# Router logits and bonus sums with weights of 64 columns instead of 128

## The chip, the core and the metric

The kernel runs on one core of a Trainium2 chip. The time is the device time of the whole program in microseconds (us); the figure that counts is the median of several executions. One further execution was profiled, and every row of a trace shown here comes from it. Engines are named as the profile names them: PE is TensorE's matmul stream, PEld its weight loads, DVE is VectorE, ACT is ScalarE, POOL is GpSimd, SP is SyncE.

## The reference: what is computed

A decoder trunk of two layers over 512 tokens of width 1024, all in float32. Layer 0 mixes tokens with a forgetting attention, layer 1 with an RWKV-7 recurrence; both also attend to 256 memory tokens. Each layer ends in a mixture of 64 experts, of which every token takes 6. Two small products matter here:

```python
# in every layer, on the 512 tokens after the first layer norm; w_router is 1024 x 64
scores = jax.nn.sigmoid((x2 @ w_router).astype(jnp.float32))
_, idx = lax.top_k(scores + router_bias.astype(jnp.float32), TOP_K)
...
# in layer 1, for each of 12 heads of 64: one sum per token and head
y = split_heads(y, N_TOK_HEADS) + jnp.sum(rh * kh * r_k, axis=-1, keepdims=True) * vh
```

## The kernel before

Everything is written by hand for five engines: each engine has its own list of instructions, in the order of the code, and waits on semaphores. A *phase* is a block with one such list per engine; it ends in a barrier of all engines. There is no scheduler, so the order of the work is the order of the lines.

**Matmuls.** In the program `pe.matmul(out, a, b)` loads `a` as weights (one column for each row of `out`) and streams the columns of `b`. Each float32 matmul of the program leaves two weight loads and two matmuls in the trace, called records below. A shape like `128*64` in a row is rows times columns of the weights that an instruction uses, `128x64` what streams.

**Output projection and router logits** (`output_projection`, one phase in each layer). The tokens are taken in four tiles of 128. PE multiplies the mixed heads with the output weights (L1823 in layer 0, L1764 in layer 1), DVE adds the residual and normalizes (L1851, then L1012 to L1022), PE transposes the normalized tile into two PSUM banks (`tiles.turn`, L1045, eight records), ACT copies both banks to `XT` (L1055; for the last tile DVE copies the second bank, L1064), and PE makes the 64 logits of each token (`logits(t)`, L1803): eight matmuls that accumulate over the width, `XT`'s 128 tokens as weights and 64 columns of `router` streaming. The list on PE is `logits(0)`, then `turn(1)`, `logits(1)`, `turn(2)`, `logits(2)`, `turn(3)`, `logits(3)`, where `turn(t)` waits for the normalized tile and `logits(t)` for the copies. The next phase (`routed_experts_tables`) begins after the barrier: ACT and DVE turn logits into routing tables while PE computes the shared expert (L374), and SP loads the weights of the third pair of experts once the ranking is known (L531). The loop over experts follows (L669, L704), and streams each expert's weights from HBM.

**RWKV inputs** (`rwkv_inputs`, layer 1). PE makes 22 blocks of 128 features for all 512 tokens, 16 records each (L2101). Between them it does small extras, once for each of six pairs of heads `i`: squares (L2057), transposes of the values (L2063), low-rank products (L2050, L2051), the diagonal blocks (L2085), and `bonuses(i)` (L2069): four matmuls, one for each tile of tokens, with 128 tokens as weights and two columns streaming (one for each head of the pair). DVE reads all 48 columns of bonuses at the end of the phase (L2281).

**Forms that the kernel has elsewhere.** In `rwkv_chunks`, `z` (L2591) and `u` (L2604) write their 128 output rows as two halves of 64, one after the other for each head:

```python
for h in range(NH):
    for half in (UPPER, LOWER):
        last = pe.matmul(slot(h)[half, :], W[c % 2][:, h, half], Z[:, h, :], start=True, stop=True)
```

Of the kernel before, what the change touches and what calls it, by code (L numbers as in the profile page):

```python
# [10 lines left out]
P = 128  # L11
# [3 lines left out]
KD = D // P  # L15
DEPTH = 2
HD = 64
NH = 12
# [4 lines left out]
E = 64  # L23
# [502 lines left out]
def load_expert(K, sp, L, e, slot, a, m, third=None):  # L526

    name = ("w_exp_gate", "w_exp_up", "w_exp_down")[m]
    src = K.in_[name].rearrange("l e r c -> (l e) r c")[bass.ds(L * E + e, 1)]
    src = src.rearrange("e (p k) f -> p (e k f)", p=P)  # L530
    sp.dma_start(third[m][a] if slot == 2 else K.W[:, slot, a, m, :], src).then_inc((K.w_gate, K.w_up, K.w_dn)[m][slot], 16)  # L531
# [1236 lines left out]
def output_projection(K, L, w_out, shared, tiles_ready=0):  # L1768

    nc, B, X = K.nc, K.banks, K.X  # L1770
    with Phase(nc) as scope:
        ln = LayerNorm(K, scope, f"ln1_{L}", K.in_["ln1_g"][L:L + 1, :], K.in_["ln1_b"][L:L + 1, :], K.W[:, 1, 1, 2, :])
        router = K.W[:, 1, 1, 1, 0:KD * E].rearrange("p (k e) -> p k e", k=KD)
        tiles = TileTurner(K, scope, f"outp_tiles{L}", [B[0], B[1]] * NT)
        places = [(slot, a, m) for slot in range(2) for m in range(3) for a in range(2) if (slot, a, m) not in LAST_PLACES]
        later = [place for place in places if place in w_out.places]
        free = [place for place in places if place not in later]
        router_loaded = scope.sem(f"outp{L}_router_loaded")
        made, added = (scope.sem(f"outp{L}_{n}") for n in ("made", "added"))
        with nc.Block() as block:  # L1780
            @block.sync
            def _(sp):
                ln.load(sp)
                sp.dma_start(router, K.in_["w_router"][L].rearrange("(p k) e -> p k e", k=KD)).then_inc(router_loaded, 16)
                shared.load(sp)
                for slot, a, m in free:
                    load_expert(K, sp, L, 2 * slot + a, slot, a, m)
                if later:
                    sp.wait_ge(made, 2 * (NT - tiles_ready))
                for slot, a, m in later:  # L1790
                    load_expert(K, sp, L, 2 * slot + a, slot, a, m)
                for t in range(NT):
                    sp.wait_ge(ln.done, 2 * t + 2)
                    sp.dma_start(K.x_rows[t * P:(t + 1) * P, :], X[:, t, :]).then_inc(K.x_stored, 16)

            @block.tensor
            def _(pe):
                def logits(t):
                    tiles.await_tile(pe, t)
                    if t == 0:  # L1800
                        pe.wait_ge(router_loaded, 16)
                    for k in range(KD):
                        pe.matmul(B[2][:, t * E:(t + 1) * E], K.XT[:, k, t * P:(t + 1) * P], router[:, k, :],  # L1803
                                  start=(k == 0), stop=(k == KD - 1))

                if tiles_ready:
                    for t in range(tiles_ready, NT):
                        for n in range(2):
                            for k in w_out.ORDER:
                                last = w_out.product(pe, t, n, k)  # L1810
                            last.then_inc(made, 1)
                        if t == 2:
                            tiles.turn(pe, ln, 0)
                    pe.wait_ge(added, 3)
                else:
                    pe.wait_ge(w_out.loaded, 16)
                    for t in range(NT):
                        for n in range(2):
                            i = 2 * t + n
                            if i >= 4:  # L1820
                                pe.wait_ge(added, i - 3)
                            for k in range(KD):
                                last = pe.matmul(B[4 + i % 4][:], K.XT[:, k, t * P:(t + 1) * P], w_out.part(k, n),  # L1823
                                                 start=(k == 0), stop=(k == KD - 1))
                            last.then_inc(made, 1)
                        if t == 2:
                            tiles.turn(pe, ln, 0)
                logits(0)
                for t in range(1, NT):
                    tiles.turn(pe, ln, t)  # L1830
                    logits(t)

            @block.scalar
            def _(act):
                for t in range(NT):
                    ln.root(act, t)
                    if t == NT - 2:
                        tiles.copy(act, 0)
                for t in range(1, NT):
                    tiles.copy(act, t)  # L1840

            @block.vector
            def _(dve):
                for t in range(NT):
                    for n in range(2):
                        i = 2 * t + n
                        if t >= tiles_ready:
                            dve.wait_ge(made, i + 1 - 2 * tiles_ready)
                        xs = X[:, t, n * 512:(n + 1) * 512]
                        bank = B[w_out.BANKS[i] if tiles_ready else 4 + i % 4]  # L1850
                        dve.scalar_tensor_tensor(xs, xs, ALPHA, bank[:], ALU.mult, ALU.add).then_inc(added, 1)  # L1851
                    dve.wait_ge(added, 2 * t + 2)
                    ln.normalize(dve, X[:, t, :], t)
                tiles.copy_last(dve)
# [119 lines left out]
def rwkv_inputs(K, R, j, weights, qmT, solvers, sems):  # L1974
# [3 lines left out]
    nc, B = K.nc, K.banks  # L1978
    with ExitStack() as scope:
        def sb(name, shape, dt=F32):  # L1980
            return scope.enter_context(nc.sbuf_tensor(f"rin_{name}", shape, dt))
# [10 lines left out]
        rk = [sb(f"rk{s}", [P, T]) for s in range(2)]  # L1992
# [6 lines left out]
        r, k, v, ew, ea, sq = tiles[0:3], tiles[3:6], tiles[6:8], tiles[8:10], tiles[10:12], R.sq[:, 0, :]  # L1999
# [14 lines left out]
        def base(i):  # L2014
            return 2 + 6 * (i // 2) + i % 2

        def main(i):
            return B[5 + i % 3]
# [7 lines left out]
        with nc.Block() as block:  # L2026
# [14 lines left out]
            def _(pe):  # L2041
# [24 lines left out]
                def bonuses(i):  # L2066
                    pe.wait_ge(rkd, i + 1)
                    for t in range(NT):
                        last = pe.matmul(B[0][:, t * NH + 2 * i:t * NH + 2 * i + 2], rk[i % 2][:, t * P:(t + 1) * P],  # L2069
                                         K.heads[:].rearrange("p (a b) -> p a b", a=2)[:, :, 0], start=True, stop=True)  # L2070
                    last.then_inc(bonus, 1)

                def diagonal(i):
# [16 lines left out]
                for i in range(TILES):  # L2090
                    b = base(i)
                    for at, what in ((b, linear), (b + 3, squares), (b + 5, turn_v), (b + 6, bonuses), (b + 8, diagonal)):
                        extras.setdefault(min(at, n_tiles - 1), []).append((what, i))
                pe.wait_ge(small, 16 * 8)
                pe.transpose(B[0][:, 0:N_VEC], weights.rows, K.ident[0:N_VEC, 0:N_VEC]).then_inc(vec_t, 1)
                for i in range(n_tiles):
# [3 lines left out]
                    for kb in range(KD):  # L2100
                        last = pe.matmul(main(i)[:], wc[i % WBUFS][:, kb, :], K.XT[:, kb, :],  # L2101
                                         start=(kb == 0), stop=(kb == KD - 1))
# [878 lines left out]
```

## Time and profile before

| | us |
|---|---|
| Median of 3 executions | 2028.06 (2027.58 to 2029.84) |
| The profiled execution, its own time | 2031.24 |
| Its span, first to last instruction | 2029.5 |
| PE busy in it | 1826.0 (90%) |
| PEld busy | 1133.4 (56%) |
| DVE busy | 803.3 (40%) |
| ACT busy | 377.4 (19%) |
| POOL busy | 375.8 (19%) |

The mean granted clock of TensorE over the span is 0.963 of full speed. Busy means that an instruction of the engine was under way; a matmul counts until its result has left the array, so PE can be busy while it could take more work. The span is 1.7 us shorter than the execution's own time, and that execution is 3.2 us above the median of the others.

### The profile page before, as it was taken

Reading aid. Unit: us, or ns where it says so; the run is one execution under the profiler, and the core shown is the slowest. Engines: PE = TensorE matmul, PEld = TensorE weight load, DVE = VectorE, ACT = ScalarE, POOL = GpSimd, SP = SyncE. Lnnn points to the kernel's source line nnn. Section 1 sums busy time; section 2 is a strip of 40 time slices with the busy share of each in tenths; the row PEclk is TensorE's granted clock in tenths of the full one; section 3 lists DMA queues with packets and bytes.
Section 4 is the critical chain, followed back from the end, with each engine's and each line's share of the span. In section 5 each row is a group of like instructions: output and inputs, shape, how many; then the busy total and the mean of one; then the engine's idle time right before and its main releaser. Section 6 shows DMA issues by size and latency. Waiting matters only on the chain. (4 is left out here: it accounts for less than half of the span.)

```text
span 2029.5 us, 34924 instructions
## 1 busy us (share of the span) xinstructions
PE 1826.0 (90%) x12000; PEld 1133.4 (56%) x12001; DVE 803.3 (40%) x2164; ACT 377.4 (19%) x866; POOL 375.8 (19%) x499
## 2 busy tenths in 40 slices
PE   9999999889999989888999679898888999997787
PEld 7888435456665646444444348755455666664443
DVE  4222753632333323226267753424632333332226
ACT  2112731011111111020244432110011111110010
POOL 8442000011111111110015642100011111111110
PEclk9999999999999999999999769898999999999999
DMA  6220133599999999996222210107599999999987
GB/s 229 83 84 21 74 153 152 213 418 405 421 420 421 420 421 421 421 365 247 73 62 73 48 35 3 50 35 285 212 419 378 422 422 423 421 423 423 423 366 293
DMA packets 144050, 541.71 MB, mean 267 GB/s; under 512 B 30902, under 2 KB 68370, under 8 KB 94174
## 3 DMA queue, kind: packets, MB, share of 16 engines
q1 hardware_dynamic: 122654, 490.20, 60.3%
q0 software_dynamic: 21312, 50.37, 6.3%
q8 instruction: 56, 0.92, 0.2%
q14 instruction: 28, 0.23, 0.0%
HBM read 521.58 MB, written 46.14 MB: 280 GB/s over the span
## 5 line engine op out<-in xcount | busy, mean ns | idle before, releaser
L669 PE MATMUL bank<-W,XT 128*64 128x256 f32 x2880 | 332.0, 388 | 50.4 <-issue 18.9
L669 PEld LDWEIGHTS bank<-W,XT 128*64 128x64 f32 x2880 | 234.8, 140 | 159.4 <-issue 42.3
L704 PE MATMUL bank<-W,ht 128*64 128x512 f32 x720 | 169.4, 612 | 14.1 <-DMA W<-in_w_exp_down_dram 7.9
L2101 PE MATMUL bank<-XT,room 128*128 128x512 f32 x352 | 156.5, 599 | 0.0
L680 DVE TENSOR_TENSOR sig<-sig,bank 128x256 f32<-128x256 f32 x72 | 30.4, 422 | 271.5 <-ACT sig L676 271.5
L682 DVE TENSOR_TENSOR h<-sig,bank 128x256 f32<-128x256 f32 x72 | 30.4, 422 | 216.0 <-PE bank L669 216.0
L722 POOL DMA_INDIRECT y_rows<-y,row x36 | 36.8, 1022 | 425.6 <-DVE y L715 425.6
L722 POOL DMA_INDIRECT y_rows<-XT,row x36 | 36.4, 1011 | 415.1 <-DVE XT L715 415.1
L2101 PEld LDWEIGHTS bank<-XT,room 128*128 128x128 f32 x352 | 66.4, 192 | 83.7 <-issue 83.3
L704 PEld LDWEIGHTS bank<-W,ht 128*64 128x64 f32 x720 | 55.9, 140 | 91.7 <-issue 82.3
L655 ACT ACTIVATE XT<-bank 128x512 f32<-128x512 f32 x74 | 44.2, 597 | 336.4 <-PE bank L647 336.4
L669 PE MATMUL bank<-third_high,XT 128*64 128x256 f32 x864 | 98.7, 380 | 7.7 <-DMA third_high<-in_w_exp_up_dram 7.7
L704 PE MATMUL bank<-third_high,ht 128*64 128x512 f32 x432 | 98.7, 597 | 7.4 <-DMA third_high<-in_w_exp_down_dram 4.6
L669 PE MATMUL bank<-room,XT 128*64 128x256 f32 x864 | 98.6, 380 | 6.7 <-DMA room<-in_w_exp_gate_dram 6.7
L676 ACT ACTIVATE sig<-bank 128x256 f32<-128x256 f32 x72 | 27.7, 384 | 387.3 <-PE bank L669 387.3
L669 PEld LDWEIGHTS bank<-room,XT 128*64 128x64 f32 x864 | 70.4, 137 | 42.3 <-DMA room<-in_w_exp_gate_dram 11.7
L669 PEld LDWEIGHTS bank<-third_high,XT 128*64 128x64 f32 x864 | 70.3, 137 | 31.9 <-DMA third_high<-in_w_exp_up_dram 10.4
L657 DVE COPY XT<-bank 128x512 f32<-128x512 f32 x74 | 51.2, 692 | 48.2 <-PE bank L647 48.2
L704 PEld LDWEIGHTS bank<-third_high,ht 128*64 128x64 f32 x432 | 32.9, 136 | 51.7 <-issue 46.3
L941 PE MATMUL bank<-W,third_high 128*128 128x512 f32 x128 | 56.6, 596 | 2.4 <-DMA W<-y_rows 2.4
L1764 PE MATMUL bank<-W,XT 128*128 128x512 f32 x128 | 57.2, 597 | 1.7 <-PEq L88 1.7
L1823 PE MATMUL bank<-w_out,XT 128*128 128x512 f32 x128 | 55.3, 593 | 1.5 <-PEq L88 1.5
(459 smaller groups left out, 2793.5 us busy)
## 6 DMA issues: line engine op xcount, KB each, us to landing
W<-in_w_exp_gate_dram SPq DMA_DIRECT2D x88, 1024.0 KB, 25.1
W<-in_w_exp_up_dram SPq DMA_DIRECT2D x88, 1024.0 KB, 27.0
W<-in_w_exp_down_dram SPq DMA_DIRECT2D x88, 1024.0 KB, 27.1
room<-in_w_exp_gate_dram SPq DMA_DIRECT2D x40, 1024.0 KB, 22.1
third_high<-in_w_exp_up_dram SPq DMA_DIRECT2D x40, 1024.0 KB, 23.6
third_high<-in_w_exp_down_dram SPq DMA_DIRECT2D x40, 1024.0 KB, 24.2
W<-y_rows SPq DMA_DIRECT2D x8, 2048.0 KB, 14.3
room<-in_rwkv_w_in_dram SPq DMA_DIRECT2D x22, 512.0 KB, 4.1
```

The source lines that it names most:

```text
L655: eng.activation(dst, B[0][:], ACT.Copy).then_inc(xt_a, 1)
L657: eng.tensor_copy(dst, B[1][:]).then_inc(xt_d, 1)
L669: last = pe.matmul((gate, up)[m][64 * a:64 * a + 64, :], xt[s][:, k, 64 * a:64 * a + 64], weights(w, a, m)[:, k * FE:(k + 1) * FE], start= ...
L676: act.activation(sig[:], gate, ACT.Sigmoid).then_inc(sigmoid_done, 1)
L680: step(dve.tensor_tensor(sig[:], sig[:], gate, ALU.mult))
L682: dve.tensor_tensor(h[:], sig[:], up, ALU.mult).then_inc(hidden_done, 1)
L704: last = pe.matmul(B[5 + half][64 * a:64 * a + 64, :], ht[:, j, 64 * a:64 * a + 64], weights(w, a, 2)[:, at:at + 512], start=(j == 0), sto ...
L722: pool.indirect_dma_start(out=K.y_rows, out_offset=bass.IndirectOffsetOnAxis(ap=row[s][:], axis=0), in_=y[s], in_offset=None, bounds_check ...
L941: last = pe.matmul(B[2 * t + half][:], self.diagonal[:, t, j, :], self.rows[:, t, BY_VECTOR + j, half * 512:(half + 1) * 512], start=False ...
L1764: return pe.matmul(self.K.banks[self.BANKS[2 * t + n]][:], self.K.XT[:, k, t * P:(t + 1) * P], self.part(k, n), start=(k == self.ORDER[0]) ...
L1823: last = pe.matmul(B[4 + i % 4][:], K.XT[:, k, t * P:(t + 1) * P], w_out.part(k, n), start=(k == 0), stop=(k == KD - 1))
L2101: last = pe.matmul(main(i)[:], wc[i % WBUFS][:, kb, :], K.XT[:, kb, :], start=(kb == 0), stop=(kb == KD - 1))
```

## The change

Both small products split the 128 token rows of each matmul into two halves of 64. Each half has its own matmul, with 64 columns of weights, and writes 64 of the output's 128 rows. The streamed operand, the accumulation over the width, the banks and the waits stay.

```diff
@@ logits(t), in output_projection
                     for k in range(KD):
-                        pe.matmul(B[2][:, t * E:(t + 1) * E], K.XT[:, k, t * P:(t + 1) * P], router[:, k, :],
-                                  start=(k == 0), stop=(k == KD - 1))
+                        for rows in (slice(0, P // 2), slice(P // 2, P)):
+                            pe.matmul(B[2][rows, t * E:(t + 1) * E], K.XT[:, k, t * P + rows.start:t * P + rows.stop], router[:, k, :],
+                                      start=(k == 0), stop=(k == KD - 1))
@@ bonuses(i), in rwkv_inputs
                     for t in range(NT):
-                        last = pe.matmul(B[0][:, t * NH + 2 * i:t * NH + 2 * i + 2], rk[i % 2][:, t * P:(t + 1) * P],
-                                         K.heads[:].rearrange("p (a b) -> p a b", a=2)[:, :, 0], start=True, stop=True)
+                        for rows in (slice(0, P // 2), slice(P // 2, P)):
+                            last = pe.matmul(B[0][rows, t * NH + 2 * i:t * NH + 2 * i + 2], rk[i % 2][:, t * P + rows.start:t * P + rows.stop],
+                                             K.heads[:].rearrange("p (a b) -> p a b", a=2)[:, :, 0], start=True, stop=True)
                     last.then_inc(bonus, 1)
```

In PE's list of the output projection of layer 0 the logits stand like this before (out and in by name, then rows x columns of the result, then how many matmuls of the program):

```order
L1823 MATMUL bank<-w_out,XT 128x512 x16
L1803 MATMUL bank<-W,XT 128x64 x8
L1045 MATMUL bank<-ident,X 128x128 x8
L1803 MATMUL bank<-W,XT 128x64 x8
L1045 MATMUL bank<-ident,X 128x128 x8
```

And like this after the change, where the lines below the edit are numbered one higher:

```order
L1824 MATMUL bank<-w_out,XT 128x512 x16
L1804 MATMUL bank<-W,XT 64x64 x16
L1045 MATMUL bank<-ident,X 128x128 x8
L1804 MATMUL bank<-W,XT 64x64 x16
L1045 MATMUL bank<-ident,X 128x128 x8
```

Nothing changes its place: each group of eight matmuls becomes one of sixteen with half as many result rows. The same holds for the bonuses, four matmuls of 128x2 before and eight of 64x2 after, and no other engine's list differs.

## Rows read from the trace of the kernel before

**Rows 1.** The page: busy time, share of the span and instructions of each engine.

```profile
PE 1826.0 (90%) x12000; PEld 1133.4 (56%) x12001; DVE 803.3 (40%) x2164; ACT 377.4 (19%) x866; POOL 375.8 (19%) x499
```

**Rows 2.** PE's timeline, layer 0: start, length, line, names, shapes, records [idle before].

```profile
337.73 1.02 PE L1823 MATMUL bank<-w_out,XT 128*128 128x512 f32 x2
338.58 1.89 PE L1803 MATMUL bank<-W,XT 128*128 128x64 f32 x16
340.31 1.10 PE L1045 MATMUL bank<-ident,X 128*128 128x128 f32 x8
342.39 2.00 PE L1803 MATMUL bank<-W,XT 128*128 128x64 f32 x16 [0.98 <-ACT XT L1055]
344.22 1.09 PE L1045 MATMUL bank<-ident,X 128*128 128x128 f32 x8
...
347.88 1.09 PE L1045 MATMUL bank<-ident,X 128*128 128x128 f32 x8
349.85 1.97 PE L1803 MATMUL bank<-W,XT 128*128 128x64 f32 x16 [0.88 <-DVE XT L1064]
352.57 1.00 PE L374 MATMUL bank<-XT,w_shg 128*128 128x512 f32 x1 [0.76 <-PEq L88]
```

**Rows 3.** DVE's timeline, layer 0: the last tile's normalization ends.

```profile
342.53 1.28 DVE L1022 SCALAR_TENSOR_TENSOR X<-X,ln_mv,W 128x1024 f32<-128x1024 f32 x1
```

**Rows 4.** PE's timeline, the same phase in layer 1.

```profile
1405.45 2.00 PE L1803 MATMUL bank<-W,XT 128*128 128x64 f32 x16 [0.98 <-ACT XT L1055]
...
1409.75 3.68 PE L1803 MATMUL bank<-W,XT 128*128 128x64 f32 x16 [0.69 <-ACT XT L1055]
1413.22 1.91 PE L1045 MATMUL bank<-ident,X 128*128 128x128 f32 x8
1416.01 3.64 PE L1803 MATMUL bank<-W,XT 128*128 128x64 f32 x16 [0.88 <-DVE XT L1064]
```

**Rows 5.** Stretches: length, busy us of five engines (instructions), PEclk, DMA share, GB/s.

```profile
338.58:351.82 13.24, 10.65 (x89) 9.97 (x87) 5.51 (x8) 2.95 (x6) 0.00 (x0) 1.00 0.10 40
1407.50:1419.65 12.15, 10.59 (x48) 9.63 (x47) 0.69 (x1) 1.79 (x3) 0.00 (x0) 0.50 0.99 386
1430.00:1440.00 10.00, 8.92 (x49) 4.11 (x48) 7.60 (x20) 0.88 (x2) 0.00 (x0) 1.00 0.10 41
1460.00:1470.00 10.00, 8.44 (x62) 6.25 (x64) 3.29 (x16) 0.38 (x1) 1.01 (x1) 0.83 1.00 390
```

**Rows 6.** SP's timeline, layer 1: the third pair of experts is asked for.

```profile
1439.77 1.47 SPq L531 DMA_DIRECT2D room<-in_w_exp_gate_dram  x2
```

**Rows 7.** PE's timeline: `u`, halves of 64, and what follows, at full clock.

```profile
1220.32 1.62 PE L2604 MATMUL bank<-room,W 128*64 128x64 f32 x48
1221.87 0.95 PE L2554 MATMUL bank<-XT,W 32*32 32x32 f32 x48
```

**Rows 8.** PE's timeline: `z`, halves of 64, at half clock.

```profile
1215.72 2.83 PE L2591 MATMUL bank<-W,rck_A 128*64 128x64 f32 x48
```

**Rows 9.** PE's timeline: from weights of 128 columns to weights of 64.

```profile
1338.39 0.59 PE L1764 MATMUL bank<-W,XT 128*128 128x512 f32 x1
1338.91 0.33 PE L2674 MATMUL bank<-room,W 128*64 128x128 f32 x2
```

**Rows 10.** PE's timeline: eight transposes right behind weights of 64 columns.

```profile
417.53 1.16 PE L647 MATMUL bank<-ident,first_x 128*128 128x128 f32 x8
```

**Rows 11.** PE's timeline: bonuses of the first two pairs, and what follows each.

```profile
1028.86 0.95 PE L2069 MATMUL bank<-heads,rin_rk 128*128 128x2 f32 x8
1029.66 0.31 PE L2063 MATMUL bank<-ident,W 128*128 128x128 f32 x1
...
1038.26 0.95 PE L2069 MATMUL bank<-heads,rin_rk 128*128 128x2 f32 x8
1039.14 0.69 PE L2050 MATMUL bank<-room 64*128 64x512 f32 x1
```

**Rows 12.** PE's timeline, end of the inputs' phase: the last diagonal waits.

```profile
1142.44 2.08 PE L2085 MATMUL bank<-W 64*128 64x128 f32 x16 [2.17 <-POOL W L2120]
```

## The prediction, made before the changed kernel ran

> **What bounds the kernel now.** I read the page first: PE is busy 90% of the span [rows 1], so the question is whether PE's work in the two edited places stands on the path to the end, and how long the new form takes there. The page's list of costly lines shows neither product near the top, so I went to PE's timeline around each.
>
> In the output projection of layer 0 the four groups of logits stand in a chain without slack [rows 2]: 16 records of logits, transposes right behind them at 340.31 and 344.22, then 0.98 us in which PE waits for ACT's copy, then the next logits. `turn(2)` can't start before `logits(1)` is through, since they share PE's list, and `logits(2)` needs the copies of `turn(2)`. After the last logits PE has nothing left in this phase, and the next begins at 352.57, 0.75 us after their end at 351.82. Its first step, the routing, reads the logits, so the phase ends with them. DVE is not late: the last tile's normalization ends at 343.81 [rows 3], and `turn(3)` starts at 347.88 [rows 2].
>
> In layer 1 the list is the same, but the granted clock differs [rows 5]: full for the whole stretch in layer 0, and one half, 1.2 GHz, from 1407.50 to 1419.65 in layer 1. The last two groups of logits take 3.68 and 3.64 us there instead of 2.00 and 1.97 [rows 2, 4]. From the second logits to the end of the last it is 1419.65 - 1405.45 = 14.20 us against 351.82 - 342.39 = 9.43 us in layer 0; half clock costs 4.8 us there.
>
> What an earlier end is worth depends on what follows. The expert loop runs with the DMA engines full (share 1.00 in 1460:1470), and such a stream gives nothing back unless it starts earlier. It does: its first request, the third pair of experts, is made at 1439.77, after the ranking [rows 6], and in the ten microseconds before it the DMA engines are nearly idle (0.10) [rows 5]. All later requests wait for experts that are done. So I let a shift of the logits pass to the end one for one.
>
> **The price of the new form.** No row of the edited lines shows it, but `u` has the same form: weights of 64 columns, halves in turn, 64 columns streaming, float32. Its 48 records take 1.62 us at full clock [rows 7], 34 ns each; the logits now take 1.73 us from start to the transposes for 16 records, 108 ns each [rows 2]. A tile's 32 records therefore cost 32/48 x 1.62 = 1.08 us. At half clock `z`, the same form again, takes 2.83 us for 48 [rows 8], so 1.89 us for 32.
>
> Against this stands the change of form. The steps of the last two L1823 records are 0.43 us apart (1.02 us for two, each 0.59) [rows 2]; from such a record to weights of 64 columns it is 1338.91 - 1338.39 = 0.52 us [rows 9]. So entering costs 0.09 us where PE doesn't wait anyway. Leaving shows in the transposes: eight take 1.16 us behind weights of 64 columns [rows 10] and 1.09 us now [rows 2], so 0.07 us more. These rows are the two bounds of a visit: nothing if a wait hides it, 0.16 us if nothing does.
>
> One rule speaks against the whole change. The Trainium skill, "TensorE: Matmul & The Clock Gate", section "Wait — 56ns, not 53.3ns?", says that with hardware decode off the sequencer spends about 62 ns on each matmul, which binds when the array's own work is shorter. By it 32 records take 1.98 us, an estimate, and the logits gain nothing. The 48 records in 1.62 us [rows 7] disagree: 34 ns each. I go by the row, here for the very form that is introduced.
>
> **The sum.**
> - Layer 0, first logits: 1.73 us to the transposes now [rows 2]; then 0.09 + 1.08 + 0.07 = 1.24; gain 0.49.
> - Second and third, which start out of a wait: 344.22 - 342.39 = 1.83 now [rows 2]; then 1.08 + 0.07 = 1.15; gain 0.68 each.
> - Last, nothing behind it: 1.97 now, 1.08 to 1.15 then; gain 0.85. Layer 0: 2.7 us.
> - Layer 1, first two: as in layer 0, 0.49 + 0.68 (the second takes 2.00 in both [rows 2, 4]).
> - Third, at half clock: 1413.22 - 1409.75 = 3.47 now [rows 4]; then 1.89 + 0.14 = 2.03; gain 1.44.
> - Last: 3.64 now, 1.89 to 1.95 then; gain 1.7. Layer 1: 4.3 us.
> - Bonuses: 8 records become 16, 16/48 x 1.62 = 0.54 us. Pairs one and three are followed by transposes: 1029.66 - 1028.86 = 0.80 now [rows 11]; then 0.09 + 0.54 + 0.07 = 0.70; gain 0.1 each. Pairs two and four are followed by products with 64 rows of weights, so a change of form is paid already: 0.88 now, 0.63 then; gain 0.2 each. Only two columns stream here, which no row with halves has; shorter streams don't make the records longer, and 0.2 us more or less per pair bounds it. Pairs five and six gain nothing: behind them PE waits 2.17 us for POOL [rows 12], which waits for DVE and not for these sums. Together 0.6 us.
>
> Total 2.7 + 4.3 + 0.6 = 7.6 us, made against the profiled execution: 2031.24 - 7.6 = 2023.6. That execution is 3.2 us above the median, and the half clock in layer 1, worth 4.8 us, may be part of this. If the median's executions have full clock there, layer 1 gains 2.7 and the total is 6.0. I take 7.0, between: 2028.06 - 7.0 = **2021.1 us**. Two notes on cover: DVE's last normalization keeps 347.88 - 343.81 = 4.1 us before `turn(3)`; the three logits ahead of it shorten by 1.9, so it doesn't become late. The stores of the tokens and the loads of weights stand on SP's queue behind semaphores of other engines, none of which this change delays.
>
> **The rivals.**
> - *The clock stays full in layer 1 (0.14).* The list of layer 0 holds full clock through 13.24 us of the same work [rows 5], so layer 1's fall is not inherent, and denser work with shorter pauses between could avoid it. Then 4.8 us come back as well, less the 1.6 us that were counted as gain at half clock: 7.6 + 3.2 = 10.8; against the median at most that, 2017.3.
> - *The clock falls in layer 0 too (0.10).* What speaks for it: half clock came in layer 1 after pauses of 0.7 to 1.0 us between short groups of records [rows 4], and the groups get shorter while the pauses stay. With the new form the stretch from the second logits on would be 9.43 - 2.2 = 7.2 us at full clock and 14.20 - 3.8 = 10.4 us as in layer 1, so 3.2 us are lost: 2024.3.
> - *The gain is given back (0.09).* If the stream of expert weights, not the routing, set the start of the expert loop, only the bonuses' 0.6 us would remain: 2027.5. The idle DMA engines before 1439.77 [rows 5, 6] speak against it.
> - *Records cost their issue, not their columns (0.05).* Place: the logits and four bonuses. If the 108 ns per record are a fixed price, twice as many records cost 1.73 us more per tile: 8 x 1.73 + 4 x 0.80 = 17 us, 2045. It decides from 54 ns per record upwards, where 32 records take the 1.73 us of now; halves that ran one after another, not side by side, would stand about there and make no difference. Rows 7, at 34 ns, speak against it [rows 7]. The sequencer's 62 ns of the page quoted above, just over that point, would end near 2031, an estimate.
>
> **How the numbers follow.** The forecast has 0.62, its own range 2019 to 2023 (6.0 to 7.6 us, with an executions' spread of about 1 us on either side). About 0.2%, 4.1 us, can be told from no change, so faster means below 2024.0. The forecast is faster in nearly all of it, the full clock always, the fall in layer 0 in half of its cases; giving back counts as the same, the issue price as slower: faster 0.78, same 0.17, slower 0.05. The range leaves out the issue price, the giving back and the edges of the clock cases: 2017.0 to 2025.3.
>
> **What the changed profile would show.** Logits of 32 records with 128*64 weights, about 1.1 us each at full clock, and the next L1045 at 1.1 to 1.2 us behind their start; the shared expert's first matmul in layer 0 2.7 us earlier than 352.57; the request for the third pair in layer 1 earlier by 7 to 8 us, and the end by the same. Bonuses of 16 records in under 0.8 us. The prediction fails if the records stand 50 ns or more apart, if the granted clock in either output projection is another than in rows 5, or if the expert loop ends no earlier by what the routing gained.

## The result and the profile after

The changed kernel takes 2015.95 us (median of 7 executions, 2009.70 to 2021.02), beside 2029.84 us for the kernel before on the same chip (7 executions, 2024.97 to 2036.68). The ratio is 0.9932, with a 95% interval of 0.9915 to 0.9948: 13.9 us less, about twice the 7.0 that were forecast, and 1 us below the range. The sign was right, the size wrong. The spread is also wider than the three executions of the prediction suggested: single executions of either kernel lie up to 7 us from their median.

The profiled execution after the change took 2021.02 us, 10.2 less than the one before. The page's busy line of the changed kernel answers to [rows 1]:

```profile
PE 1816.4 (90%) x12176; PEld 1117.3 (55%) x12177; DVE 802.9 (40%) x2164; ACT 377.2 (19%) x866; POOL 375.4 (19%) x499
```

PE has 176 records more and 9.6 us less busy time. PE's timeline of the output projection of layer 0 after the change answers to [rows 2]:

```profile
338.47 1.15 PE L1804 MATMUL bank<-W,XT 128*64 128x64 f32 x32
339.56 1.16 PE L1045 MATMUL bank<-ident,X 128*128 128x128 f32 x8
342.18 1.15 PE L1804 MATMUL bank<-W,XT 128*64 128x64 f32 x32 [1.47 <-ACT XT L1055]
343.26 1.16 PE L1045 MATMUL bank<-ident,X 128*128 128x128 f32 x8
345.15 1.15 PE L1804 MATMUL bank<-W,XT 128*64 128x64 f32 x32 [0.73 <-ACT XT L1055]
346.24 1.16 PE L1045 MATMUL bank<-ident,X 128*128 128x128 f32 x8
348.27 1.15 PE L1804 MATMUL bank<-W,XT 128*64 128x64 f32 x32 [0.88 <-DVE XT L1064]
350.18 2.81 PE L374 MATMUL bank<-XT,w_shg 128*128 128x512 f32 x6 [0.76 <-PEq L88]
```

Each group of logits has 32 records and takes 1.08 to 1.09 us to the transposes, as worked out from `u`. From the first logits to the shared expert (L374) it is now 11.71 us, before 352.57 - 338.58 = 13.99 [rows 2]: 2.28 us gained, not 2.7. The reader sees where the rest stayed: the second logits wait 1.47 us for ACT, before 0.98 [rows 2]. ACT's timeline of the changed kernel, same stretch:

```profile
340.86 0.29 ACT L1026 ACTIVATE ln_mv<-ln_mv 128x1 f32<-128x1 f32 x1 [13.35 <-DVE ln_mv L1014]
341.06 1.06 ACT L1055 ACTIVATE XT<-bank 128x512 f32<-128x512 f32 x2
```

and of the kernel before:

```profile
341.07 0.29 ACT L1026 ACTIVATE ln_mv<-ln_mv 128x1 f32<-128x1 f32 x1 [13.36 <-DVE ln_mv L1014]
341.27 1.07 ACT L1055 ACTIVATE XT<-bank 128x512 f32<-128x512 f32 x2
```

ACT's list has the last tile's root (L1026) ahead of the second tile's copies, and the root waits for DVE. So these copies start 2.59 us after the first logits now and 2.69 before, however early the transposes are through. Of the first logits' 0.49 us only 0.10 arrive.

The changed kernel's windows over this phase, in layer 0 and then in layer 1, answer to [rows 5] (length, busy us of five engines with their instructions, PEclk, DMA share, GB/s):

```profile
338.47:350.04 11.57, 7.87 (x153) 6.99 (x152) 5.51 (x8) 2.95 (x6) 0.00 (x0) 1.00 0.12 47
1398.00:1410.40 12.40, 8.95 (x155) 7.18 (x153) 5.51 (x8) 2.95 (x6) 0.00 (x0) 1.00 0.82 330
```

The granted clock is full in both layers, where layer 1 had half before [rows 5]. The stage takes 11.85 us there instead of 18.91. The request for the third pair of experts, in the changed kernel's timeline of SP's queue, answers to [rows 6]:

```profile
1430.14 1.48 SPq L531 DMA_DIRECT2D room<-in_w_exp_gate_dram  x2
```

It comes 9.6 us earlier than at 1439.77, and the span ends 10.2 us earlier. The bonuses in the changed kernel, PE's timeline, answer to [rows 11]:

```profile
1031.46 0.63 PE L2071 MATMUL bank<-heads,rin_rk 128*64 128x2 f32 x16
1032.03 0.66 PE L2064 MATMUL bank<-ident,W 128*128 128x128 f32 x4
...
1040.74 0.63 PE L2071 MATMUL bank<-heads,rin_rk 128*64 128x2 f32 x16
1041.30 0.69 PE L2051 MATMUL bank<-room 64*128 64x512 f32 x1
```

A pair takes 0.57 and 0.56 us to what follows, before 0.80 and 0.88: 0.2 and 0.3 us gained where 0.1 and 0.2 were forecast.

So the two stages gain 2.3 us and, with the clock, 7.1 in this pair of profiles. But how often does layer 1 fall to half clock, and does that make 13.9 us of medians?

### The profile page after: what moved, and what is told of

It is laid out like the page before. It is cut to its first block and busy times, and to the rows that moved or that the text cites. A ratio compares the mean times of both kernels' runs of the same rounds, so it can differ in the third digit from the quotient of the medians.

```text
span 2019.3 us, 35276 instructions
## 1 busy us (share of the span) xinstructions
PE 1816.4 (90%) x12176; PEld 1117.3 (55%) x12177; DVE 802.9 (40%) x2164; ACT 377.2 (19%) x866; POOL 375.4 (19%) x499
```

## The experiments

Two theories stood at the start. The first: the gain beyond the stages' own is half clock in layer 1's output projection, which whole weights mostly fall into and split ones avoid. The second: it lies in the expert loops. Beside them stood the rival of the prediction, that a record has a price of its own.

All medians below stand beside the kernel before on the same chip. The gain in us is one minus the ratio, times the median of before.

**Logits alone, bonuses alone.** Of the diff shown, the first hunk alone or the second alone.

> The logits are split, the bonuses are as before. If the bonuses gain the 0.6 us of the forecast, this kernel stands within 1 us of the full change, some 13 us under before. If the excess over the forecast came from the bonuses, it gains no more than 7 us. In the trace the 32 records of a tile's logits take 1.15 us at full clock in both layers.

> The bonuses are split, the logits are as before. Forecast: 0.6 us less than before, no difference that a measurement tells. If the bonuses carry part of the excess, 5 us or more less. Pairs one and three: 0.10 us less from their start to the next product, pairs two and four 0.2 us less. The profile also shows once more how the old logits stand with the clock in both layers: where half clock is granted, 3.4 to 3.7 us for 16 records.

Logits alone: 2018.88 us against 2028.56, ratio 0.9955 (0.9937 to 0.9972), a gain of 9.1 us (5.7 to 12.8). Bonuses alone: 2024.75, ratio 0.9982 (0.9967 to 0.9998), 3.7 us (0.4 to 6.7). The bonuses' own stage loses about 0.6 us, as forecast: from its first squares (L2057) to the next phase's first matmul (L1601) it is 141.7 or 141.8 us in all eleven profiles with whole bonuses and 141.2 on average in the seven with split ones. So most of what their run seems to have gained is not in the work that was edited.

**One half after the other.** All eight products of one half, then all of the other, where the change alternates between them; the bonuses are whole.

```diff
-                    for k in range(KD):
-                        for rows in (slice(0, P // 2), slice(P // 2, P)):
+                    for rows in (slice(0, P // 2), slice(P // 2, P)):
+                        for k in range(KD):
```

> Each tile's logits are still split, but all eight matmuls of the first half come before all eight of the second, so that two halves never alternate. If the form gains because two halves of the array work side by side, a half alone goes at about 58 ns a record and a tile's 32 records take 1.9 us instead of 1.15: no gain against before, or up to 1 us lost, apart from what the clock does. If it gains because a record with 64 columns of weights is short by itself (34 ns), 1.15 us as in the changed kernel, and 10 us or more less.

It takes 2026.64 us, ratio 0.9994 (0.9978 to 1.0010), a gain of 1.2 us (-2.0 to 4.5). PE's timeline of that kernel, layer 0:

```profile
338.69 1.90 PE L1804 MATMUL bank<-W,XT 128*64 128x64 f32 x32
340.52 1.16 PE L1045 MATMUL bank<-ident,X 128*128 128x128 f32 x8
342.41 1.90 PE L1804 MATMUL bank<-W,XT 128*64 128x64 f32 x32 [0.73 <-ACT XT L1055]
```

The same 32 records with the same weights take 1.83 us to the transposes, 57 ns each, instead of 34, and the stage keeps its length (13.92 us). So what shortens the group is that neighbouring records write different halves and run side by side; with half the columns alone, twice as many records at 57 ns cost as much as sixteen at 108 did [rows 2]. In this kernel neighbouring records also accumulate into the same rows, which is not separated here; the old bonuses accumulate nothing, and their records took 100 ns each all the same [rows 11]. The Trainium skill, "TensorEngine Tiling (Array Packing)", section "Key Properties", says that different tiles of the array can load weights and multiply in parallel; these two runs agree, with 34 and 57 ns.

**PE kept busy in the pauses.** Two products into a bank that nobody reads, after each turned tile, on the kernel before.

```diff
                 for t in range(1, NT):
                     tiles.turn(pe, ln, t)
+                    for _ in range(2):
+                        pe.matmul(B[7 if tiles_ready else 3][:, 0:NT * E], K.ident[:],
+                                  K.rank[:].rearrange("p t e -> p (t e)"), start=True, stop=True)
                     logits(t)
```

> Before, with two extra products of 128x256 in float32 into an unread bank behind each tile's transposes, where PE waits about 1 us for the copies; the logits stay whole. They cost PE 0.85 us in a wait of 0.98 us, so at most 0.2 us of delay for each of three tiles in two layers. If half clock in the output projection is what the old kernel loses beyond its records, the clock stays full there and the gain is up to 4.8 us in each layer in which it would have fallen: 3 to 9 us less than before. If the clock has no part in it, 0 to 1 us more than before.

2029.81 us, ratio 1.0001 (0.9988 to 1.0013); the stage keeps 13.99 and 14.14 us, at full clock. Filling the pauses costs nothing and gains nothing. Since the plain kernel mostly has full clock there too (below), this run can't say that the filling kept it.

**One layer alone, and the change again.** The logits split where `L == 0` alone, or where `L == 1` alone, with whole bonuses; then the change unaltered.

```diff
-                        for rows in (slice(0, P // 2), slice(P // 2, P)):
+                        for rows in (slice(0, P // 2), slice(P // 2, P)) if L == 0 else (slice(0, P),):
```

> The changed kernel once more, unaltered, beside more executions of before. The stages of the traces give 2.3 us for each layer's logits and about 0.6 us for the bonuses, 5.2 us in all. If what lies above this in the first comparison (13.9 us) is the spread of executions, this run lands between 5 and 10 us less than before; if the change has a further effect, such as shorter stretches at half clock later, 12 us or more less again.

> Logits split in layer 0 alone, bonuses as before. By the stages 2.3 us less, from the first logits to the shared expert 11.7 us in layer 0 and 14.1 us in layer 1 (18.9 where half clock comes). If an effect beyond the stage belongs to layer 0, such as the routing and the expert loop behind it, 5 us or more less.

> Logits split in layer 1 alone, bonuses as before. By the stages 2.3 us less, 14.0 us in layer 0 and 11.8 us in layer 1. If executions of before often have half clock in layer 1's output projection, as the profiled one did, and the split avoids it, up to 7 us less; if an effect beyond the stage belongs to layer 1, the same.

The change again: 2016.31 us against 2028.35, ratio 0.9933 (0.9909 to 0.9957), 13.6 us. Layer 0 alone: 2023.27, ratio 0.9969 (0.9955 to 0.9984), 6.3 us. Layer 1 alone: 2025.37, ratio 0.9979 (0.9964 to 0.9994), 4.3 us. With the bonuses' 3.7 the parts add up to the whole, and each lies above its stage, which lost 2.3, 2.3 and 0.6. No profile of any kernel here has half clock in layer 0's output projection, so the first theory explains nothing there.

**The list in another order.** On top of the change, PE turns tile `t` before the logits of tile `t - 1`, and ACT copies the second tile ahead of the last root.

```diff
-                logits(0)
                 for t in range(1, NT):
                     tiles.turn(pe, ln, t)
-                    logits(t)
+                    logits(t - 1)
+                logits(NT - 1)
...
                     if t == NT - 2:
                         tiles.copy(act, 0)
-                for t in range(1, NT):
+                        tiles.copy(act, 1)
+                for t in range(2, NT):
```

> The full change, and PE turns tile t before it makes the logits of tile t-1, while ACT copies the second tile before it takes the last tile's root. The wait for the copies (0.7 to 1.5 us, three times a layer) then lies under logits. In layer 0 the last tile's normalization ends at 343.6 in the changed kernel; 1.2 us of transposes, 1.9 us of copies with their pauses and 1.2 us of logits behind it would end the logits at about 347.9 instead of 349.4: 1.5 to 2 us less in each layer than the full change, 3 to 4 us in all. If ACT's early copy delays the root instead, no gain.

2012.89 us, ratio 0.9919 (0.9895 to 0.9942). PE's timeline of that kernel, layer 0:

```profile
341.02 1.15 PE L1804 MATMUL bank<-W,XT 128*64 128x64 f32 x32
342.10 1.16 PE L1045 MATMUL bank<-ident,X 128*128 128x128 f32 x8
343.19 1.15 PE L1804 MATMUL bank<-W,XT 128*64 128x64 f32 x32
345.34 1.16 PE L1045 MATMUL bank<-ident,X 128*128 128x128 f32 x8 [0.99 <-DVE X L1022]
346.43 2.10 PE L1804 MATMUL bank<-W,XT 128*64 128x64 f32 x64
349.28 1.96 PE L374 MATMUL bank<-XT,w_shg 128*128 128x512 f32 x4 [0.76 <-PEq L88]
```

ACT's copies are hidden now, the stage takes 8.26 and 8.41 us, and DVE's normalization, which had slack before [rows 3], is what PE waits for. It has the lowest median of all kernels here; its lead over the change alone, 3.4 us beside 6.9 us of shorter stages, is smaller than the two intervals.

**The kernel before, four more profiles**, to count how often layer 1 falls.

> The kernel before, unaltered, one more profile (the first of four). The full change gained 13.9 and 13.6 us, of which its own stages show 5.2 (2.3 in each output projection, 0.6 in the bonuses). Theory one: the old logits often run into half clock in an output projection, as in layer 1 of the first profile, which costs 4.8 us there; then about half of the eight stages of these four looks last 18 to 19 us instead of 14.0. Theory two: the rest lies behind the logits, in the routing and the expert loop; then those two stages together last 2 us or more longer in each layer than with the new logits (555 and 554 us there). Theory three: neither, and the rest is not in any one stage.

> The kernel before, unaltered, the second of four looks; what each theory expects is as for the first: 18 to 19 us from logits to shared expert in about half of the stages (one), routing and expert loop over 557 us (two), or no stage that stands out (three).

> The kernel before, unaltered, the third of four looks; as for the first: 18 to 19 us from logits to shared expert in about half of the stages (one), routing and expert loop over 557 us (two), or no stage that stands out (three).

> The kernel before, unaltered, the fourth look; as for the first: 18 to 19 us from logits to shared expert in about half of the stages (one), routing and expert loop over 557 us (two), or no stage that stands out (three).

Only one of the four has the fall. In g2_old_look PE's timeline in layer 1 shows it by the length of the third logits:

```profile
1411.25 2.00 PE L1803 MATMUL bank<-W,XT 128*128 128x64 f32 x16 [0.98 <-ACT XT L1055]
1413.09 1.80 PE L1045 MATMUL bank<-ident,X 128*128 128x128 f32 x8
1415.58 3.68 PE L1803 MATMUL bank<-W,XT 128*128 128x64 f32 x16 [0.69 <-ACT XT L1055]
```

The others take 14.14 or 14.15 us for the stage, not 18.9. Of all eight profiles with whole logits in that place and the old order (e4_fill_before among them), two have the fall: on average 2/8 x 4.8 = 1.2 us. That is the first theory's share, and it leaves about 7 us open. Routing and loop together, which the second theory wants over 557 us, are so in six of the eight layers of these four (554.3 to 558.6).

**Is it the shorter stage or the split form?** Two kernels cross these. One takes the other order of the list with whole weights everywhere (the diff above, on the kernel before). The other is the change with one product into an unread bank in the middle of each tile's logits:

```diff
                     for k in range(KD):
+                        if k == KD // 2:
+                            pe.matmul(B[7 if tiles_ready else 3][:, 0:NT * E], K.ident[:],
+                                      K.rank[:].rearrange("p t e -> p (t e)"), start=True, stop=True)
```

> Whole weights of 128 columns everywhere, but each tile is turned before the logits of the tile before it, and ACT copies the second tile before it takes the root of the last. The stage from the first logits to the shared expert should fall from 13.99 to between 9.5 and 11 us in layer 0 and from 14.14 (or 18.91 at half clock) likewise in layer 1, with no split form at all. Theory A (a shorter stage is worth more than its own length, because the expert loop behind it then waits less for memory): 10 us or more faster. Theory B (what was gained beyond the stage belongs to the split form): 6 to 8 us, just what the stages lose. Theory C (a shift is worth less than its length, since the clock's falls then lie elsewhere): under 5 us.

> The whole change, with one 128x256 product into a bank that nobody reads in the middle of each tile's logits, so that the stage is about as long as before (13.8 to 14.3 us) although the logits are split; the bonuses stay split. Theory A (the gain beyond the stage comes from the earlier start of what follows): only what the bonuses alone gave is left, 2 to 5 us. Theory B (it belongs to the split form, wherever the stage ends): 8 to 11 us remain. In the profile theory A wants idle stretches of the DMA engines back in the loop of layer 0 (1.4 to 2.9 us), theory B wants none.

The other order alone: 2022.99 us against 2028.57, ratio 0.9978 (0.9962 to 0.9994): a gain of 4.5 us (1.2 to 7.7), where the stages lost 4.2 + 4.2 = 8.3 (they take 9.84 and 9.99 us). The padded change: 2026.03, ratio 0.9980 (0.9965 to 0.9994), a gain of 4.1 us (1.2 to 7.1), with stages of 14.08 and 14.23. So split logits that end no sooner seem to add nothing to what the bonuses alone gave, which would be against theory B; but the padded kernel's loops differ from both in their waits (below), so this comparison doesn't decide. And a shorter stage was not worth more than its length but less, which is against theory A, and near theory C. Theory A's sign in the profile, idle memory in the loop of layer 0 of the padded kernel, did not show either.

**The changed kernel, two more profiles.**

> The changed kernel unaltered, one profile. If the earlier start keeps the expert loops fed, the loop of layer 0 is near 511 us long and its DMA engines never idle for more than 0.2 us in it; if not, 513 to 516 us with 1 to 3 us idle, as whole logits had in most profiles. Layer 1: no half clock in the output projection, 11.85 us.

> As the look before it: loop of layer 0 near 511 us without idle DMA engines, output projection of layer 1 at full clock; half clock in it (about 15 us instead of 11.85) would say that the fall there was avoided by luck in the profiles until now.

Both have full clock in layer 1's output projection, and no idle memory in layer 0's loop (511.5 and 510.2 us). With them five profiles of the kernel before and four of the changed one lie side by side. The means of the stages, in us, between the first starts on PE of each part:

```
                                    before (5)   after (4)   difference
start to logits, layer 0              340.7        339.2         1.6   not edited
logits to shared expert, layer 0       14.0         11.7         2.3
routing, layer 0                       43.0         43.9        -0.9
expert loop, layer 0                  513.8        511.2         2.5
chunks of RWKV and its memory         250.9        249.0         1.9   not edited
logits to shared expert, layer 1       16.1         11.9         4.2   1.9 of it half clock
expert loop, layer 1                  514.2        510.2         4.0
all the rest                                                    -0.3
own time of the execution            2033.5       2018.1        15.4
```

The excess has a place now: 6.5 us are in the expert loops, which no line of the diff touches. The size is rough: these five executions of the kernel before average 5 us above its median, the four of the changed kernel 2 us above theirs.

**What the loops did.** The third pair's request stands 21.9 to 22.5 us ahead of the loop's first matmul in every profile, so the shift does reach the loop. Inside, about 96 us later, the DMA engines have read what was asked for, and SP asks for the next gate weights as soon as PE has finished the gate products of the pass that held their room. The timeline of SP's queue for g4_old_look in layer 1, where the loop starts at 1463.75:

```profile
1548.70 0.81 SPq L531 DMA_DIRECT2D W<-in_w_exp_down_dram  x2
1565.05 0.86 SPq L531 DMA_DIRECT2D room<-in_w_exp_gate_dram  x2
```

and for h4_new_look, where it starts at 1452.34:

```profile
1532.72 0.81 SPq L531 DMA_DIRECT2D W<-in_w_exp_down_dram  x2
1549.07 0.86 SPq L531 DMA_DIRECT2D room<-in_w_exp_gate_dram  x2
```

The second request comes 101.3 us into the loop in the first and 96.7 us in the second. Windows over the 4.65 us from 96.2 us into the loop, g4_old_look (columns as in the windows above):

```profile
1559.98:1564.63 4.65, 4.65 (x41) 3.19 (x39) 1.17 (x4) 0.36 (x1) 1.27 (x2) 1.00 0.00 0
```

and the same place in h4_new_look:

```profile
1548.57:1553.22 4.65, 4.65 (x45) 3.62 (x40) 0.84 (x2) 0.63 (x2) 0.83 (x1) 1.00 0.92 294
```

The DMA share is 0.00 in the one and 0.92 in the other: for 4.65 us nothing is read, where the loop's reading otherwise hardly stops. The late pass goes with a lower granted clock in the 96 us before, g4_old_look and then h3_new_look, the shortest loop:

```profile
1463.75:1559.75 96.00, 81.77 (x563) 50.71 (x564) 26.41 (x102) 8.87 (x18) 12.13 (x12) 0.90 1.00 413
```

```profile
1449.90:1545.90 96.00, 83.46 (x614) 53.52 (x616) 28.22 (x107) 9.85 (x19) 14.21 (x14) 0.95 1.01 418
```

0.90 means that of these 96 us 19.8 were granted at half clock; 0.95 means 9.7. All 18 profiles together, layer 1, by the time of that request (us into the loop); idle is the sum of gaps over 0.2 us between the DMA packets of the loop:

```
                  logits  half clock  request   DMA idle  loop
h3_new_look       split       9.7       94.9      0.0     508.5
e2_bonus_only     whole      14.6       96.6      0.0     509.8
h4_new_look       split      15.2       96.7      0.0     510.0
f1_full_again     split      15.4       97.1      0.4     510.1
f3_layer1_only    split      15.3       97.7      1.2     511.1
f4_pipelined      split      16.3       97.7      1.2     511.2
e1_logits_only    split      15.4       97.9      0.6     511.2
h2_padded         split      15.9       98.0      1.3     511.2
after             split      16.8       98.2      2.2     512.0
f2_layer0_only    whole      16.3       98.4      1.6     511.7
h1_pipelined_old  whole      16.2       98.5      1.6     511.9
g2_old_look       whole      17.0       98.9      2.7     512.8
before            whole      17.1       99.0      2.7     512.7
e3_in_turn        split      18.2       99.7      3.2     513.5
g4_old_look       whole      19.8      101.3      4.9     515.0
g3_old_look       whole      19.9      101.5      4.7     514.8
g1_old_look       whole      19.8      101.5      4.7     515.4
e4_fill_before    whole      25.1      103.3      4.7     516.7
```

The columns run together: more half clock, a later request, idle memory, and a longer loop, about 1.2 us for each idle one. In layer 0 eight profiles have idle memory (0.7 to 3.0 us; request at 97.4 us or later; loops 514.6 us on average) and ten have none (request at 96.7 or earlier; 511.4 us). All eight have whole logits in layer 0; of the nine with split ones in any form none has it, of the whole ones only the first profile of before. But half clock alone doesn't set the request: in layer 0 e3_in_turn, with split logits, has 18.7 us of it and asks at 95.9, e4_fill_before, with whole ones, has 18.1 us and asks at 99.5.

**What stands ahead of the half clock.** In the first 75 us of a loop PE stands still once or twice for several us ahead of a pass, and the row names no releaser ("issue"). PE's timeline of g1_old_look in layer 0 (whole logits, loop from 394.28):

```profile
439.74 9.76 PE L669 MATMUL bank<-W,XT 128*64 128x256 f32 x64 [3.49 <-issue]
460.81 9.47 PE L669 MATMUL bank<-W,XT 128*64 128x256 f32 x64 [5.41 <-issue]
```

and of f1_full_again, the change, at the same two passes (loop from 394.02):

```profile
442.79 9.61 PE L669 MATMUL bank<-W,XT 128*64 128x256 f32 x64 [4.55 <-issue]
458.11 7.11 PE L669 MATMUL bank<-W,XT 128*64 128x256 f32 x64
```

The second wait is missing in the change. Windows of g1_old_look over that wait and over the start of the pass behind it, then of f1_full_again over the start of the same pass:

```profile
455.40:460.81 5.41, 0.00 (x1) 0.01 (x1) 0.69 (x1) 0.00 (x0) 2.02 (x2) 0.81 1.01 416
460.81:466.00 5.19, 5.19 (x26) 2.98 (x28) 0.00 (x0) 0.00 (x0) 0.00 (x0) 0.54 1.02 417
```

```profile
458.11:463.00 4.89, 4.89 (x48) 3.94 (x46) 1.11 (x2) 0.38 (x1) 2.03 (x2) 1.00 1.02 421
```

So the half clock comes while PE stands still, and the pass behind the wait pays for it. The DMA queues of g1_old_look from 455.3 to 455.7, where this wait begins, hold one packet (packets, MB, share) of a queue that the profile calls `instruction`:

```profile
q8 instruction: 1, 0.02, 17.0%
```

The same holds for all 63 such waits in the 36 loops of the 18 profiles: 2.6 to 5.6 us long, and a 16 KB packet on that queue begins within 0.6 us of the wait's beginning. Outside the loops such a packet comes once for 257 matmul and weight load records on average; in a loop the last one comes 63 to 72 us in, though PE goes on for over 400 us more, over the same instructions again. I read this as PE waiting for its own list to be loaded, the first time that it reaches each part of the loop. Which loops have which wait goes with the edits:

- Layer 0: all nine profiles with whole logits have a second wait of 5.0 to 5.4 us, none of the nine with split logits has it. The padded kernel and the one with one half after the other are among these nine, so neither the speed of the logits nor the end of the stage decides. Loops: 514.2 and 511.4 us on average, 2.9 less.
- Layer 1: all have both waits, but the first is 2.6 to 3.1 us in six of the seven profiles with split bonuses and 4.3 to 4.8 in the other twelve, the padded kernel's among them. Loops: 510.3 and 513.2 us on average, 2.9 less.

What sets the kernels with less waiting apart is the length of PE's list ahead of the loop, which moves the places where a load falls due (in layer 1 the padded kernel's list, longer still, is back at the old wait). That this is the reason is argued: no kernel here changes the length of the list and nothing else.

**Do the parts add up?** Two stages of 2.28 us, the bonuses' 0.6, the clock's 1.2 and the two loops' 2.9 make about 12 us of the 13.6 and 13.9 measured. Logits alone would give 8.7 (measured 9.1), bonuses alone 3.5 (3.7), layer 0 alone 5.2 (6.3), layer 1 alone 3.5 (4.3), the padded change 3.3 to 4.5 (4.1), one half after the other 2.9 to 4.1 (1.2, interval to 4.5). The other order with whole weights would give 8.3 or more and gave 4.5, with an interval that ends at 7.7: it alone doesn't fit. The clock as a whole does not carry the difference: within a kernel 0.001 more of the mean granted clock goes with 1.2 to 1.3 us less, but this mean is 0.9677 over 83 executions of the kernel before and 0.9689 over 15 of the changed one, worth 1.5 of the 13.3 us between their mean times.

## Why the prediction was right and wrong

**The price of the new form: right.** 32 records in 1.08 us, by `u` and not by the rival's issue price, with the cost of leaving the form (1.16 against 1.09 us for the transposes [rows 2]) as forecast. One half after the other, at 57 ns a record, shows where the rival would have decided.

**Layer 0, 2.7 us: mis-sized, measured 2.28.** The failing term is the first logits' 0.49. The prediction followed the chain on PE and took each wait for ACT as fixed in length. For the second tile it isn't: ACT is held by the last tile's root, whose time DVE sets, so the wait grew from 0.98 to 1.47 us and 0.10 arrived. The other three gave 0.67, 0.70 and 0.81. The list in the other order, which moves that copy ahead, shows the wait gone.

**Layer 1, 4.3 us: the clock was taken as given.** With full clock it is again 2.28 us (14.14 to 11.86 where only layer 1 is split). The half clock of the one profile is in two of eight of that phase, so the rival of full clock was right that the fall is not inherent, but the kernel before mostly has full clock by itself: the 4.8 us hold for a quarter of the profiles, and on average they count for about 1.2. That the profile of the prediction had the fall was chance.

**Bonuses, 0.6 us: right in sum**, 0.6 in the stage, with 0.2 and 0.3 us for the two pairs shown instead of 0.1 and 0.2. The 3.7 us of the run with bonuses alone are not in that stage; its interval, from 0.4, would allow the stage's own.

**The step that failed: "So I let a shift of the logits pass to the end one for one."** Up to the expert loop it holds. Behind it, the loop's length is no constant: over 18 profiles it is 508.5 to 516.7 us in layer 1 and 510.0 to 515.6 in layer 0, by how late PE's early passes release room for the next weights, and these passes wait less in the changed kernel: a wait of 5.0 to 5.4 us is gone in layer 0, and one of 4.3 to 4.8 is 2.6 to 3.1 in layer 1. The sum let the loop keep its length and had no term for it; the loops' part is 6.5 us between the unaltered profiles, of which the DMA engines' idle time is (1.3 + 3.9) - 0.65 = 4.6 us. That a shift isn't worth its length in general shows best in the other order with whole weights: 8.3 us of stages, 4.5 of time.

**The range failed with it**: "an executions' spread of about 1 us on either side" came from three executions; over 86 later executions of the kernel before they lay between 2020.9 and 2040.0 us.

**What stays open.** That PE's list is what moved the waits in the loops is argued from the rows and not tested by a kernel that lengthens the list alone. How much of a late pass is the wait and how much the half clock behind it is not separated. The other order with whole weights gained 4.5 us where its stages lost 8.3, and no row here says why. About 3.5 us of the difference of the profiles (start and chunks) lie in parts without an edit, one of them ahead of any edit, and are spread of the executions as far as these runs tell.

## What to carry to other kernels

Here float32 matmuls with 64 columns streaming and weights of 128 columns took two fifths less time as two halves of 64 that alternate (1.08 us instead of 1.73); one half of the whole accumulation after the other gave nothing (1.83). Before a gain in such a group is counted, read the list of each engine that answers to it: an in-order root or copy ahead of the needed one keeps the old time. And a stage ahead of a stream from memory is not priced by its own length alone: look at when the stream's next requests are made and what the engine that releases them waits for ahead of them, its own instructions too, in several profiles, not one.

## What was not expected of the hardware

- Records of the halved form that stream 2 columns take as long as those that stream 64: 16 in 0.57 us before a transpose in the bonuses, 16 in 0.61 in the padded logits (340.24 to 340.85).
- The same code runs at half clock in some executions and at full in others: of eight profiles of one phase two had it, and the first, the only one that the prediction saw, was one of them.
- PE stands still for 2.6 to 5.6 us in the first passes of a loop, each time beginning with a 16 KB packet of the queue `instruction`, and work that is added long before the loop can make such a wait come or go.
- The memory stream of the expert loop has one weak place, 96 us in, where a pass that ends 4.6 us later empties the DMA engines for 4.65 us; later requests found them busy.
